# A residual addition moved from VectorE to GpSimd in a two-layer encoder kernel

## What was changed

GpSimd makes xT = xT + hT, tile by tile, in all three blocks of each layer. VectorE only scales, and counts each scaled tile on a new semaphore, y_scaled; GpSimd waits for it, adds, and counts x_updated. After cross-attention VectorE's order within a step is scaled(b), then low(b - 2). GpSimd's 20 loads for the next layer are issued ahead of the last block's additions instead of at the next layer's head.

```diff
             def postnorm(l, k, gain):
 
                 dve.wait_ge(rstd_ready, l * 6 + k + 1)
-                for a in range(0, KM + 2, 2):
-                    if a >= 2:
-                        for b in (a - 2, a - 1):
-                            tt(xT[:, b, :], xT[:, b, :], hT[:, b, :], ALU.add).then_inc(x_updated, 1)
-                    if a < KM:
-                        for b in (a, a + 1):
-                            stt(hT[:, b, :], hT[:, b, :], ffn_gain(b) if k == 5 else vec(gain, b), RS, ALU.mult, ALU.mult)
-                    dve.drain()
+                for b in range(KM):
+                    stt(hT[:, b, :], hT[:, b, :], ffn_gain(b) if k == 5 else vec(gain, b), RS, ALU.mult, ALU.mult) \
+                        .then_inc(y_scaled, 1)
+                dve.drain()
...
-                def updated(b):
-                    stt(hT[:, b, :], hT[:, b, :], vec("norm_x_post", b), RS, ALU.mult, ALU.mult)
-                    dve.drain()
-                    tt(xT[:, b, :], xT[:, b, :], hT[:, b, :], ALU.add).then_inc(x_updated, 1)
+                def scaled(b):
+                    stt(hT[:, b, :], hT[:, b, :], vec("norm_x_post", b), RS, ALU.mult, ALU.mult).then_inc(y_scaled, 1)
...
-                updated(0)
-                updated(1)
+                scaled(0)
+                scaled(1)
                 for b in range(2, KM):
+                    scaled(b)
                     low(b - 2)
-                    updated(b)
                 low(KM - 2)
                 low(KM - 1)
...
-            for l in range(DEPTH):
+            def add_residual(l, k):
+
+                for b in range(KM):
+                    wait(y_scaled, l * 24 + 8 * k + b + 1)
+                    pool.tensor_tensor(xT[:, b, :], xT[:, b, :], hT[:, b, :], ALU.add).then_inc(x_updated, 1)
+
+            def load_vectors(l):
...
+            load_vectors(0)
+            for l in range(DEPTH):
+
                 wait(vec_loaded, (l + 1) * 16 * 19)
...
+                add_residual(l, 0)
                 phase_end(pool, l, 2)
...
                 wait(xa_stored, (l + 1) * 32)
+                add_residual(l, 1)
+                if l + 1 < DEPTH:
+                    load_vectors(l + 1)
+                add_residual(l, 2)
```

More of the change, by code:

```diff
@@ L364, in build_program @@
         vec_loaded, vec_turned, vec_ready = sem("vec_loaded"), sem("vec_turned"), sem("vec_ready")
-        sq_act, sq_dve, sums_done, rstd_ready, h_ready = (
-            sem(n) for n in ("sq_act", "sq_dve", "sums_done", "rstd_ready", "h_ready"))
+        sq_act, y_scaled, sums_done, rstd_ready, h_ready = (
+            sem(n) for n in ("sq_act", "y_scaled", "sums_done", "rstd_ready", "h_ready"))
         est_stored, est_free = [sem(f"est_stored{i}") for i in range(4)], sem("est_free")
```

## The program it belongs to

```python
def _rmsnorm(x, g):
    x32 = x.astype(jnp.float32)
    y = x32 * lax.rsqrt(jnp.mean(x32 * x32, axis=-1, keepdims=True) + RMS_EPS)
    return (y * g.astype(jnp.float32)).astype(x.dtype)

def _layer(x, past, mem_k, mem_v, l, mw, ow):
    ...
    y, new_state = _mixer_sublayer(_rmsnorm(x, norm_mix_pre), past, l, mw)
    x = x + _rmsnorm(y, norm_mix_post)
    x = x + _rmsnorm(_cross_attention(_rmsnorm(x, norm_x_pre), mem_k, mem_v, w_xq, w_xo), norm_x_post)
    x = x + _rmsnorm(_swiglu(_rmsnorm(x, norm_ffn_pre), w_ffn_in, w_ffn_out), norm_ffn_post)
    return x, new_state
```

## Baseline

| | |
|---|---|
| median of 3 runs | 2880.22 us (2878.37 to 2882.38) |
| the profiled execution | 2874.14 us, its span 2872.3 us |
| TensorE (PE) busy | 2750.8 us, 96% |
| VectorE (DVE) busy | 1611.0 us, 56% |
| ScalarE (ACT) busy | 753.7 us, 26% |
| GpSimd (POOL) busy | 244.2 us, 9% |
| chain that ended last | PE 80%, DVE 8%, ACT 3%, DVEq 3%, DMA 2%, issue 2% |

### One profiled run, no edit

One profiled execution on the slowest core, in us unless ns is written; L12 is line 12 of the kernel. 1 busy time (PEld: TensorE's weight loads), 2 busy tenths in 40 slices (PEclk: granted clock), 3 DMA queues, 4 the chain that ended last, 5 costly groups with the idle time before them and its releaser, 6 DMA issues.

```text
span 2872.3 us, 63037 instructions
## 1 busy us (share of the span) xinstructions
PE 2750.8 (96%) x26472; PEld 2571.1 (90%) x26472; DVE 1611.0 (56%) x2967; ACT 753.7 (26%) x1803; POOL 244.2 (9%) x423
## 2 busy tenths in 40 slices
PE   7999999999999989999989999999999998999998
PEld 6877889999999789999988778899999996999997
DVE  5444665666664266664374455556666533766633
ACT  1143343333332330000112433433223324200001
POOL 1221112000000100000001211110000000000000
PEclk9999999999999999999999999999999999999999
DMA  4453436222263133333234434452224532233231
GB/s 136 127 144 105 144 107 170 72 72 65 82 173 100 46 89 89 89 87 88 77 90 132 120 111 139 103 160 72 72 68 115 153 92 73 71 89 89 85 88 58
DMA packets 420762, 290.26 MB, mean 101 GB/s; under 512 B 38544, under 2 KB 386352, under 8 KB 420352
## 3 DMA queue, kind: packets, MB, share of 16 engines
q1 hardware_dynamic: 398496, 228.64, 28.7%
q0 software_dynamic: 21984, 57.59, 6.3%
HBM read 232.12 MB, written 54.07 MB: 100 GB/s over the span
## 4 chain that ended last, share of the span: by engine, by line
PE 80%; DVE 8%; ACT 3%; DVEq 3%; DMA 2%; issue 2%; ACTq 0%; SPq 0%
PE PS L744 35%; PE PS L813 10%; PE PS L1116 8%; PE PS L1049 7%; PE PS L722 4%; PE PS L1258 2%; DMA U<-gate_scratch 2%; ACT U L1373 1%; PE PS L859 1%; PE PS L1090 1%; ACT U L1376 1%; PE PS L895 1%; PE PS L763 1%; PE PS L974 1%; PE PS L1194 1%
## 5 line engine op out<-in xcount | busy, mean ns | idle before, releaser
L744 PE MATMUL PS<-U_r,WHI 128*128 128x272 f32 x2656 | 474.4, 289 | 12.5 <-DVEq L2285 9.0
L1376 ACT COPY U<-PS 128x272 f32<-128x272 f32 (+9 forms) x782 | 273.1, 373 | 728.3 <-PE PS L1116 139.8
L1865 DVE CAST WHI<-ring 128x1024 fp32r<-128x1024 f32 (+1 forms) x240 | 164.1, 684 | 473.3 <-PE PS L744 365.3
L744 PEld LDWEIGHTS PS<-U_r,WHI 128*128 128x128 f32 x2656 | 386.1, 188 | 18.1 <-DVEq L2285 13.2
L744 PE MATMUL PS<-brT_r,WHI 128*128 128x272 f32 x1728 | 357.3, 288 | 1.4 <-DVEq L1876 1.4
L744 PE MATMUL PS<-U_r,WLO 128*128 128x272 f32 x1696 | 350.0, 288 | 0.0
L744 PE MATMUL PS<-hT_r,WHI 128*128 128x272 f32 x1696 | 349.7, 288 | 0.0
L1875 DVE TENSOR_TENSOR WLO<-ring,WHI 128x1024 fp32r<-128x1024 f32 (+1 forms) x240 | 289.7, 1207 | 19.4 <-issue 1.3
L744 PE MATMUL PS<-brT_r,WLO 128*128 128x272 f32 x1344 | 278.2, 288 | 0.0
L744 PEld LDWEIGHTS PS<-brT_r,WHI 128*128 128x128 f32 x1728 | 271.5, 188 | 2.2 <-DVEq L1876 2.2
L813 PE MATMUL PS<-U_r,WHI 128*128 128x272 f32 x832 | 261.6, 314 | 12.2 <-ACT U L1376 12.0
(11 more groups left out here) (336 smaller groups left out, 4291.5 us busy)
## 6 DMA issues: line engine op xcount, KB each, us to landing
ring<-in_w_in_dram SPq DMA_DIRECT2D x126, 512.0 KB, 4.3
ring<-in_w_ffn_in_dram SPq DMA_DIRECT2D x88, 512.0 KB, 3.8
ring<-in_w_ffn_out_dram SPq DMA_DIRECT2D x32, 448.0 KB, 3.7
proj_scratch<-U POOLq DMA_DIRECT2D x104, 136.0 KB, 2.1
U<-proj_scratch SPq DMA_DIRECT2D x48, 272.0 KB, 4.2
ring<-in_w_branch_dram SPq DMA_DIRECT2D x48, 256.0 KB, 3.2
gate_scratch<-U POOLq DMA_DIRECT2D x88, 136.0 KB, 3.2
U<-gate_scratch SPq DMA_DIRECT2D x44, 272.0 KB, 2.9
```

Of the source, the lines that this page charges most:

```text
L744: ins = mm(PS[:, 2 * q + h, 0:HT], w, half(x, h), start=(first and k == 0 and n == 0), stop=(last and k == kn - 1 and n == len(terms) - 1))
L1376: return act.copy(out, in_)
L1865: copy(hi, src)
```

## On the chip

The kernel now needs 0.52% more time.

The changed kernel takes 2893.32 us (median of 5 runs, 2889.65 to 2895.38) against 2880.22 us (median of 5 runs, 2874.62 to 2882.38): 13.1 us more, ratio 1.0052, 95% interval 1.0039 to 1.0064. The profiled execution took 2894.12 us, its span 2892.2 us.

What follows compares the result with a forecast made beforehand. The prediction took the additions into the residual as links of the chain: 10.4 us at layer ends, 9.6 after mixers and 7.4 after cross-attention made +27 us, +24 with some overlap; it forecast 2904 us, range 2875 to 2915.

Steps and rivals of the forecast that it cites:

- The conflict that it named: GpSimd's additions and VectorE's scalings, both with two SBUF inputs, mostly don't overlap; +27 us, +24 with some overlap; chance 0.65.
- The price of GpSimd's addition: One addition on GpSimd: between VectorE's 0.72 us and twice that, 1.44; taken as 1.3 us.
- That scalings and additions mostly don't overlap: Post-norms: a tile costs 0.78 + 1.3 = 2.1 us, eight 16.6 us instead of 11.4; chance 0.65.
- After the mixers: Scalings and additions after each mixer stage: +4.8 us, twice, 9.6 us in the sum.
- After cross-attention: VectorE's loop there: a tile costs 0.78 + 0.78 + 1.3 = 2.86 us against 2.40, +3.7 us twice.
- Between the layers: End of the first layer, after the FFN: eight tiles 16.6 us instead of 11.4, no slack, +5.2 us.
- At the end: End of the last layer, before the final transposes: eight tiles 16.6 us instead of 11.4, no slack, +5.2 us.
- That asking earlier for the vectors moves no wait: GpSimd's vector loads for the next layer: asking for them earlier changes no wait.
- The strongest other side: Free overlap: post-norms stay at 11.2 us, after cross-attention gains 3 to 4 us twice, kernel about 2873 us; faster 0.12.

## Looking back

### Why the kernel became slower, and by half of what was forecast

The prediction was 24 us slower; the kernel became 13.1 us slower. The conflict that it named was there, but the amount forecast for each stretch except the last was nearly twice too large or more.

**Main cause.** In each post-norm (the scalings and additions after the mixers and after the FFN), eight additions lie on the path to the next norm, or to the last transposes. GpSimd takes 1.32 us for one that VectorE made in 0.72. By itself that would cost nothing, since the additions could overlap the scalings: in a run that read the reciprocal root from PSUM, so that a scaling had one tile less to read from SBUF, eight additions took 10.49 us, the stretch after the mixers was 29.84 us against 29.82 before the change, and the kernel took 2883.0 us against 2877.3 (of the rest, 1.8 us lay after cross-attention, which was not freed, 0.9 between the layers and 2.3 at the end). What made the loss is that an addition on GpSimd and a scaling with two SBUF inputs on VectorE get in each other's way: beside each other they took 1.81 and 1.85 us instead of 1.32 and 0.78, a pair every 1.78 us, and eight tiles took 13.8 us from first to last addition. With the additions of the post-norms put back on VectorE the kernel took 2877.5 us, the same as before the change (ratio 0.9999, 0.9990 to 1.0008); with only those after cross-attention put back it stayed 11.2 us slower. The Trainium skill, "SBUF — State Buffer", section "Who interferes with whom", says that VectorE instructions with two SBUF inputs contend with GpSimd instructions that read SBUF, and those with at most one, outside the two-port modes, don't. The run with the root in PSUM agrees with both halves: 1.81 us became 1.31.

**The price of GpSimd's addition** was taken in the prediction as 1.3 us, between VectorE's 0.72 and twice that. It measured 1.32, or 1.83 times VectorE's. Right.

**That scalings and additions mostly don't overlap** was right, and its size was wrong. The prediction added 0.78 + 1.3 = 2.1 us a tile and took off 3 us in all for some overlap. Measured are 1.78 us a tile while both engines run, and 1.33 for the last tile, when no scaling is left. So 0.3 us of each pair is hidden. The Trainium skill, "SBUF — State Buffer", section "Summary: rules for kernel authors", says that where the two contend, the second to issue is blocked until the first has finished; an estimate by that is 0.78 + 1.32 = 2.10 us a pair, and here the measured 1.78 decides. The additions began 0.87 us after the first scaling, seven came at 1.78 and one at 1.33, and the eight ended after 14.6 us, not 16.6: 3.2 us later than before (11.4), not 5.2.

**After the mixers** +4.8 us was forecast and +1.9 measured, twice. The last square ended 15.3 us after the first scaling instead of 12.1, 3.2 us later, and 1.3 us of that was hidden: TensorE reached the sums 0.45 us after the last square before the change, and now did 22 of the 32 sum products while the last squares were still being made.

**After cross-attention** +3.7 us was forecast and +1.1 and +0.7 measured. This is the term that missed most in proportion. The prediction's 2.86 us a tile took scaling, low part (the low half of a split operand, made by VectorE) and addition one after the other. In the trace a tile took 2.49 us against 2.40: the addition ran for 1.82 us beside the low part and most of the next scaling, and only 0.67 us of each 2.49 had no addition running. The third addition ended 6.23 us after the first scaling instead of 5.49, and five steps of 0.09 us more each followed: together 1.2 us, about what the stretch lost.

**Between the layers** +5.2 us was forecast, with nothing hidden, and +2.9 measured (18.80 against 15.94 us). The last square ended 15.8 us after the first scaling instead of 12.1, and 0.9 us of these 3.7 was hidden, as TensorE now did more of its sums while the last squares were still being made.

**At the end** +5.2 us was forecast and +5.75 measured (23.95 against 18.20 us). That this is close is luck, as it is made of other parts. The additions gave 3.2 us (second transposes start 14.64 us after the first scaling, before 11.45). The second transposes took 4.02 us instead of 2.40, at a granted clock of 0.58 instead of 1.00: 1.6 us. The remaining 1.0 us lies behind the last copy out of PSUM, in the stores: 4.7 us from there to the end instead of 3.7. That GpSimd's queue also holds the stores of the first half of the output was not in the prediction. How much it can cost was shown with the root in PSUM, where 6.2 us passed behind the last copy, 2.5 more than before the change. With the five stores issued by SyncE it was 2.1. The end stretch fell by only 2.1 us of these 4.1, from 20.50 to 18.38, because the last transposes ran at the lower clock in that profile and took 2.0 us more.

**That asking earlier for the vectors moves no wait** holds, but the reason was not looked at: the 20 loads were issued from 959.8 us before the change and from 1043.5 us after it, later rather than earlier, and both are long before their first use, which was at 1431.9 us before the change and comes some 6 us later now. The kernel with these later loads and the post-norms on VectorE took the time of the kernel before.

**The strongest other side**, free overlap with a gain of 3 to 4 us after each cross-attention, did not occur. Where overlap was made free, in the post-norms, it only drew level: the eight additions ended 11.36 us after the first scaling after the mixers, against the 11.39 that VectorE needed alone. After cross-attention, where the gain was to lie, it was not tried.

Left open: which share of the 1.6 us of slow transposes is due to the change (last section).

### What to carry to other kernels

An idle engine helps only if its own pace along the chain beats the one it replaces, together with what it does to the engine it works beside. Before moving an elementwise step to GpSimd, count the SBUF inputs of what VectorE runs meanwhile, and move one of them to PSUM if it can be (in this kernel that brought the move back to level, not to a gain). Count its casts from SBUF to SBUF too: they were drawn out although they have only one input there. Then look at what else stands in the new engine's queue: here five stores waited behind eight additions, and with the root in PSUM 6.2 us passed behind the last copy instead of 3.7.

### What the runs showed of the hardware

- An addition of two fp32 tiles of 128 x 544 takes 1.32 us on GpSimd and 0.72 us on VectorE.
- The two engines don't simply take turns for whole instructions: 0.78 + 1.32 = 2.10 us of work (2.01 by the paces of 0.70 and 1.31 in rows of eight) took 1.78. And the records of both engines contain the waiting (1.85 and 1.81 us after the mixers), so busy time on the page rose by 9.6 us on VectorE although it did less.
- A scaling whose second tensor is in PSUM is not faster by itself: eight took 5.62 us, and eight with both tensors in SBUF and GpSimd idle take 5.66, as in the next norm of the changed kernel. Its worth is that it leaves GpSimd's additions at 1.3 us. Casts of weights from SBUF to SBUF were also drawn out beside GpSimd's additions, from 0.69 to 1.62 and 1.91 us.

```profile
919.47 5.66 DVE L1832 SCALAR_TENSOR_TENSOR hT<-xT,VT,U 128x544 f32<-128x544 f32 x8 [10.71 <-ACTq L1411]
```

- The granted clock of the last 20 transposes is not set by the wait right before them alone. The mean of the stretch is the third number from the right (PEclk, DMA share, GB/s). First before the change, then after it, then with the reciprocal root in PSUM, and last with the first half's stores from SyncE too:

```profile
2865.50:2867.90 2.40, 2.35 (x20) 2.08 (x20) 1.04 (x2) 1.17 (x2) 0.00 (x0) 1.00 0.59 210
```

```profile
2882.90:2886.90 4.00, 4.00 (x20) 3.69 (x20) 1.08 (x2) 1.17 (x2) 2.59 (x5) 0.58 0.69 252
```

```profile
2873.60:2876.00 2.40, 2.39 (x20) 2.09 (x20) 1.08 (x2) 1.17 (x2) 2.40 (x5) 1.00 0.51 188
```

```profile
2871.70:2876.20 4.50, 4.40 (x20) 3.86 (x20) 1.38 (x2) 1.21 (x3) 0.00 (x0) 0.54 0.56 202
```

In the last two TensorE did the same before: it waited 7.79 us, transposed for 4.53 us and waited 0.64 and 0.65 us; yet one ran at the upper level (2.4 GHz) and the other near the lower (1.2 GHz). So the 1.6 us that the changed kernel lost there can't be put down to its longer wait of 2.69 us from these runs.
